# Attention rope scores as two stacked fp32r passes, VectorE mask, unrotated rope projections, and the first scores moved

### What is the reference?

```python
q = (rmsnorm(c_q, g_cq) @ w_uq).reshape(B, S, 8, 128 + 64)
q_nope, q_pe = jnp.split(q, [128], axis=-1)
q = jnp.concatenate([q_nope, apply_rope(q_pe, cos, sin)], axis=-1)
kv = (rmsnorm(c_kv, g_ckv) @ w_ukv).reshape(B, S, 8, 128 + 128)
k_nope, v = jnp.split(kv, [128], axis=-1)
k_pe = apply_rope(k_rope[:, :, None, :], cos, sin)      # one rotary key for all heads
k = jnp.concatenate([k_nope, jnp.broadcast_to(k_pe, (B, S, 8, 64))], axis=-1)
# blocks of 128 queries; mask: key chunk (64) <= query chunk
s = jnp.einsum('bqhd,bkhd->bhqk', qb, k) * scale
s = jnp.where(mask, s, -jnp.inf)
o = jnp.einsum('bhqk,bkhv->bqhv', softmax(s), v)

def apply_rope(x, cos, sin):
    x1, x2 = jnp.split(x, 2, axis=-1)
    return jnp.concatenate([x1 * c - x2 * s, x1 * s + x2 * c], axis=-1)
```

### What does the change do?

The second, half-swapped copies of the key and query rope weights go, with their products. VectorE now makes the swap by reading the product's bank in four pieces of 32 partitions. GpSimd takes the difference of the two parts. Query ropes are stored as a top in 64 partitions and a remainder in the other 64 (`qps`), the key's top and remainder each in both halves (`kps_hi`, `kps_lo`), so that two fp32r passes over 128 partitions replace the float32 product over 64. VectorE writes the mask's value over the masked quarter of each diagonal block instead of TensorE's one-row product. The tiles' order changes, and exponentials and the next head's scores wait for parts of a head. The first head's scores stand ahead of the last four value products. The diff without the changes of memory layout, semaphore declarations and constant masks:

```diff
@@ -386,8 +385,10 @@
 
 
         s_bank = [(1, 384), (2, 0), (1, 0), (0, 0)]
-        s_order = [0, 2, 3, 1]
-        s_ready = [2, 4, 2, 3]
+        s_order = [1, 3, 0, 2]
+        s_ready = [1, 2, 4, 4]
+        Q_BANKS = [5, 6, 7, 0, 5, 6, 7, 0, 5, 6, 7, 5]
+        N_D = len(Q_BANKS)
         p_off = [0, 128, 384, 768]
         t_bank = [(3, 0), (4, 0), (5, 0), (4, 384)]
         t_off = [0, 512, 896, 1152]
@@ -416,7 +417,7 @@
             for i in range(len(pieces)):
                 sp.dma_start(piece(i), pieces[i]).then_inc(piece_in[i], 16)
 
-            sp.wait_ge(piece_used, 1)
+            sp.wait_ge(qkD_mm, N_D)
             for n in range(N_UNITS):
                 if n >= 3:
 
...
@@ -529,25 +526,20 @@
             arrived(pool, PC_C + 1)
             kr = piece(PC_C + 1)[:, :, P:P + ROPE]
             for r in range(2):
-                pool.tensor_copy(wkr[:, :, 0, ROPE * r:ROPE * (r + 1)], kr).then_inc(wkr_ok, 1)
-                pool.tensor_copy(wkr[:, :, 1, ROPE * r:ROPE * r + HR], kr[:, :, HR:ROPE]).then_inc(wkr_ok, 1)
-                pool.tensor_copy(wkr[:, :, 1, ROPE * r + HR:ROPE * (r + 1)], kr[:, :, 0:HR]).then_inc(wkr_ok, 1)
+                pool.tensor_copy(wkr[:, :, ROPE * r:ROPE * (r + 1)], kr).then_inc(wkr_ok, 1)
 
             for half in range(2):
                 arrived(pool, PC_UQ + half)
-                if half:
-
-                    pool.wait_ge(qkD_mm, 4)
                 wq = piece(PC_UQ + half).rearrange("p k (h c) -> p k h c", c=QW)[:, :, :, NOPE:QW]
-                pool.tensor_copy(wpe[:, 0], wq).then_inc(wpe_ok, 1)
-                pool.tensor_copy(wpe[:, 1, :, :, 0:HR], wq[:, :, :, HR:ROPE]).then_inc(wpe_ok, 1)
-                pool.tensor_copy(wpe[:, 1, :, :, HR:ROPE], wq[:, :, :, 0:HR]).then_inc(wpe_ok, 1)
-                if half == 0:
-                    pool.wait_ge(kr_mul, 2)
-                    pool.tensor_tensor(kpe[:], ropeA[:], ropeB[:], ALU.add).then_inc(kpe_ok, 1)
-                for j in range(2 * half, 2 * half + 2):
-                    pool.wait_ge(qkD_sb, 2 * j + 2)
-                    pool.tensor_tensor(qpe[:, j], ropeA[:], ropeB[:], ALU.add).then_inc(pe_add, 1)
+                pool.tensor_copy(wpe[half][:], wq).then_inc(wpe_ok, 1)
+
+            for s in range(5):
+                if s == 0:
+                    pool.wait_ge(kr_mul, 1)
+                else:
+                    pool.wait_ge(qkD_sb, s)
+                past(pool, rope_lo, s - 1)
+                pool.tensor_tensor(turned_v[s % 2][:], turn_c[s % 2][:], turn_s[s % 2][:], ALU.subtract).then_inc(pe_add, 1)
 
             pool.wait_ge(o_sb, NH)
             pool.iota(aid_less[:], pattern=[[S, 2], [P, NT]], base=-EMPTY, channel_multiplier=1,
@@ -708,13 +700,21 @@
                 act.activation(uq_hi[half][:], nope(piece(PC_UQ + half)), ACT.Copy).then_inc(w_top, 1)
 
             def wpe_top(half):
-                act.wait_ge(wpe_ok, 3 * half + 3)
-
-                if half == 0:
-                    act.wait_ge(kr_mm, 2)
-                else:
-                    act.wait_ge(qkD_mm, 4)
-                act.activation(wpe_hi[:], wpe[:], ACT.Copy).then_inc(w_top, 1)
+                act.wait_ge(wpe_ok, half + 1)
+
+                if half:
+                    act.wait_ge(kr_mm, 1)
+                act.activation(wpe_hi[half][:], wpe[half][:], ACT.Copy).then_inc(w_top, 1)
+
+            def rope_top(s):
+                act.wait_ge(pe_add, s + 1)
+                if s == 0:
+                    act.activation(kps_hi[:], turned_v[0][:], ACT.Copy).then_inc(rope_hi, 1)
+                    return
+                for r in range(2):
+                    c = slice(ROPE * r, ROPE * (r + 1))
+                    ins = act.activation(qps[c, 2 * (s - 1) + r], turned_v[s % 2][c], ACT.Copy)
+                ins.then_inc(rope_hi, 1)
 
             uq_top(0)
             def c_square(c):
...
@@ -744,6 +744,7 @@
             for c in range(3, 5):
                 c_top(c)
             wpe_top(0)
+            rope_top(0)
 
             for a in range(16):
                 act.wait_ge(qkA_mm, a + 1)
@@ -751,21 +752,24 @@
                 act.activation(dst, bank[1 + a % 4][:], ACT.Copy).then_inc(qkA_sb, 1)
                 if a == 1:
                     uq_top(1)
-                if a == 4:
+                if a == 2:
                     wpe_top(1)
+                if a in (5, 6, 9, 10):
+                    rope_top((5, 6, 9, 10).index(a) + 1)
                 if a in (5, 6):
                     arrived(act, PC_UKV)
                     act.activation(ukv_hi[:, a - 5], piece(PC_UKV)[:, a - 5], ACT.Copy).then_inc(w_top, 1)
 
             def softmax_exp(hd):
-                for i in range(NT):
-
-                    if i == 0:
-                        act.wait_ge(s_neg, hd + 1)
+                for n, i in enumerate(s_order):
+
+                    if n % 2 == 0:
+                        act.wait_ge(s_neg, 2 * hd + n // 2 + 1)
+                    if n == 0:
                         past(act, pt_mm, hd - 1)
                     act.activation(pr[hd % 2][:, p_off[i]:p_off[i] + P * (i + 1)], scores(i), ACT.Exp,
-                                   bias=mx[:, hd % 2, i:i + 1], scale=SCALE,
-                                   accum_out=rs[:, hd % 2, i:i + 1]).then_inc(s_exp, 1)
+                                   bias=mx[:, hd % 2, n:n + 1], scale=SCALE,
+                                   accum_out=rs[:, hd % 2, n:n + 1]).then_inc(s_exp, 1)
 
             def probs_out(hd):
                 act.wait_ge(pt_mm, hd + 1)
@@ -788,7 +792,7 @@
 
                     act.wait_ge(*unit_read[n - 2])
                 else:
-                    act.wait_ge(piece_used, 1)
+                    act.wait_ge(qkD_mm, N_D)
                 act.activation(unit_view(unit_hi[n % 2], n), unit_view(unit_raw[n % 3], n), ACT.Copy)\
                     .then_inc(unit_top, 1)
 
@@ -1068,7 +1072,25 @@
                 weight_rest(W_UQ + 2 * half, nope(rest_of(PC_UQ + half)), nope(piece(PC_UQ + half)), uq_hi[half][:])
 
             def wpe_rest(half):
-                weight_rest(W_UQ + 2 * half + 1, wpe_lo[:], wpe[:], wpe_hi[:])
+                weight_rest(W_UQ + 2 * half + 1, wpe_lo[half][:], wpe[half][:], wpe_hi[half][:])
+
+            def rope_parts(s, b):
+                past(dve, pe_add, s - 1)
+                dve.tensor_tensor(turn_c[s % 2][:], bank[b][:], cosT[:], ALU.mult)
+                for q in range(4):
+                    o, n = slice(HR * q, HR * (q + 1)), slice(HR * (q ^ 1), HR * ((q ^ 1) + 1))
+                    ins = dve.tensor_tensor(turn_s[s % 2][o], bank[b][n], sinT[n], ALU.mult)
+                return ins
+
+            def rope_rest(s):
+                dve.wait_ge(rope_hi, s + 1)
+                if s == 0:
+                    dve.tensor_tensor(kps_lo[:], turned_v[0][:], kps_hi[:].bitcast(F32), ALU.subtract).then_inc(rope_lo, 1)
+                    return
+                for r in range(2):
+                    c, o, hd = slice(ROPE * r, ROPE * (r + 1)), slice(ROPE * (1 - r), ROPE * (2 - r)), 2 * (s - 1) + r
+                    ins = dve.tensor_tensor(qps[o, hd], turned_v[s % 2][c], qps[c, hd].bitcast(F32), ALU.subtract)
+                ins.then_inc(rope_lo, 1)
 
 
             for t in range(NT):
@@ -1096,11 +1118,11 @@
                 dve.wait_ge(ss_mm, n + 1)
                 dve.tensor_scalar(rbc[:, n], bank[5 + n][:], 1.0 / (QL, KVL)[n], None, ALU.mult).then_inc(mean_ok, 1)
                 dve.wait_ge(root_ok, n + 1)
-                invert((ropeA, ropeB)[n][:], rbc[:, n], scratch)
+                invert((turn_c, turn_s)[n][0][:], rbc[:, n], scratch)
 
             def c_scale(c):
                 g = gcq[:, c:c + 1] if c < 3 else gckv[:, c - 3:c - 2]
-                dve.scalar_tensor_tensor(cT[:, c], cT[:, c], g, (ropeA if c < 3 else ropeB)[:], ALU.mult, ALU.mult)\
+                dve.scalar_tensor_tensor(cT[:, c], cT[:, c], g, (turn_c if c < 3 else turn_s)[0][:], ALU.mult, ALU.mult)\
                     .then_inc(cT_ok, 1)
 
             def c_rest(c):
@@ -1127,47 +1149,53 @@
 
             dve.wait_ge(rope_in, 32)
             dve.wait_ge(kr_mm, 1)
-            dve.tensor_tensor(ropeA[:], bank[7][:], cosT[:], ALU.mult).then_inc(kr_mul, 1)
-            dve.wait_ge(kr_mm, 2)
-            dve.tensor_tensor(ropeB[:], bank[0][:], sinT[:], ALU.mult).then_inc(kr_mul, 1)
+            rope_parts(0, 7).then_inc(kr_mul, 1)
 
             dve.wait_ge(ws_sb, 3)
             dve.memset(wsT[CHUNK:P, :, 0:CHUNK], 0.0).then_inc(ws_zero, 1)
             uq_rest(1)
-            DB = [5, 6, 7, 0]
-            for d in range(16):
+            wpe_rest(1)
+            rope_rest(0)
+
+            def value_out(n):
+                dve.wait_ge(qkD_mm, n + 5)
+                t, q = n // 2, n % 2
+                dve.tensor_copy(vv[:, t, 4 * q:4 * q + 4].rearrange("p h v -> p (h v)"), bank[Q_BANKS[n + 4]][:])\
+                    .then_inc(qkD_sb, 1)
+
+            for d in range(4):
```

(141 more changed lines are left out.)

### What does the profiler show before the change?

One profiled execution on the slowest core, in us unless ns is written; L12 is line 12 of the kernel. 1 busy time (PEld: TensorE's weight loads), 2 busy tenths in 40 slices (PEclk: granted clock), 3 DMA queues, 4 the chain that ended last, 5 costly groups with the idle time before them and its releaser, 6 DMA issues.

```text
span 1323.6 us, 15788 instructions
## 1 busy us (share of the span) xinstructions
PE 1230.4 (93%) x5704; PEld 939.5 (71%) x5704; DVE 838.5 (63%) x956; ACT 751.5 (57%) x890; POOL 469.2 (35%) x317
## 2 busy tenths in 40 slices
PE   2999899999999999998679999999999999999386
PEld 1777455788888888887357777777777777777265
DVE  4463224323333252434669999999999999999564
ACT  4232234521233232223448999999999999999434
POOL 2011000000000040100027778877877778775000
PEclk9999779999999999999879999999999999999689
DMA  9000201122223324362459999999999999998411
GB/s 346 20 1 0 96 0 33 64 96 96 96 96 96 96 69 154 112 247 80 174 205 374 386 378 386 378 383 384 390 391 388 381 385 378 391 385 345 162 80 48
DMA packets 91175, 283.52 MB, mean 214 GB/s; under 512 B 17408, under 2 KB 51200, under 8 KB 65408
## 3 DMA queue, kind: packets, MB, share of 16 engines
q1 hardware_dynamic: 71536, 263.73, 52.0%
q10 hardware_dynamic: 9200, 10.83, 2.4%
q0 software_dynamic: 10400, 8.42, 2.2%
HBM read 285.29 MB, written 23.33 MB: 233 GB/s over the span
## 4 chain that ended last, share of the span: by engine, by line
PE 88%; DVE 6%; ACT 3%; issue 1%; ACTq 1%; DMA 1%; POOL 0%; SPq 0%; POOLq 0%; DVEq 0%
PE bank L1543 18%; PE bank L1545 17%; PE bank L1544 17%; PE bank L1858 9%; PE bank L1862 9%; PE bank L1849 5%; PE bank L1870 4%; PE bank L1649 2%; PE bank L1648 2%; PE bank L1668 1%; PE bank L1537 1%; PE bank L1760 1%; PE bank L1660 1%; DMA y<-y_rows 1%; PE bank L1652 1%
## 5 line engine op out<-in xcount | busy, mean ns | idle before, releaser
L1315 DVE TENSOR_TENSOR gu_lo<-gu,gu_hi 128x2048 fp32r<-128x2048 f32 x130 | 292.2, 2288 | 36.3 <-ACT gu_hi L895 36.1
L895 ACT ACTIVATE gu_hi<-gu 128x2048 fp32r<-128x2048 f32 x130 | 241.8, 1910 | 0.0
L1177 DVE TENSOR_TENSOR unit_lo<-unit_raw,unit_hi 128x2048 fp32r<-128x2048 f32 (+1 forms) x36 | 80.3, 2231 | 152.9 <-ACT unit_hi L792 152.8
L588 POOL DMA_INDIRECT xg<-m_rows,idx_x x65 | 132.8, 2043 | 72.3 <-PE bank L1849 68.9
L1321 DVE TENSOR_TENSOR dn_lo<-dn,dn_hi 128x2048 fp32r<-128x2048 f32 x65 | 148.3, 2282 | 1.1 <-ACT dn_hi L930 1.1
L1858 PE MATMUL bank<-gu_hi,xs 128*128 128x512 f32 x520 | 137.1, 406 | 5.8 <-issue 4.6
L792 ACT ACTIVATE unit_hi<-unit_raw 128x2048 fp32r<-128x2048 f32 (+1 forms) x36 | 65.5, 1821 | 127.7 <-PE bank L1545 118.0
L1862 PE MATMUL bank<-gu_lo,xs 128*128 128x512 f32 x520 | 128.4, 389 | 0.0
L596 POOL COPY idx_y<-tabs 64x1 int32 (+1 forms) x65 | 124.3, 1913 | 0.0
L930 ACT ACTIVATE dn_hi<-dn 128x2048 fp32r<-128x2048 f32 x65 | 124.1, 1910 | 0.0
L582 POOL COPY idx_x<-toks 64x1 int32 (+1 forms) x65 | 106.2, 1634 | 25.2 <-DVE toks L1387 25.2
(11 more groups left out here) (326 smaller groups left out, 2355.8 us busy)
## 6 DMA issues: line engine op xcount, KB each, us to landing
gu<-in_w_e_gate_dram SPq DMA_DIRECT2D x65, 1024.0 KB, 8.7
gu<-in_w_e_up_dram SPq DMA_DIRECT2D x65, 1024.0 KB, 11.3
dn<-in_w_e_down_dram SPq DMA_DIRECT2D x65, 1024.0 KB, 6.8
unit_raw<-in_w_in_dram SPq DMA_DIRECT2D x20, 1024.0 KB, 4.9
unit_raw<-in_w_gproj_dram SPq DMA_DIRECT2D x8, 768.0 KB, 4.5
unit_raw<-in_w_mla_o_dram SPq DMA_DIRECT2D x4, 1024.0 KB, 4.5
unit_raw<-in_w_out_dram SPq DMA_DIRECT2D x4, 1024.0 KB, 4.8
wpg<-in_w_ple_gate_dram SPq DMA_DIRECT2D x4, 1024.0 KB, 11.0
```

Of the source, the lines that this page charges most:

```text
L588: pool.indirect_dma_start(out=xg[b][0:CAP, :], out_offset=None, in_=m_dram[:, :], in_offset=bass.IndirectOffsetOnAxis(ap=idx_x[b][:], axis=0),
L895: act.activation(gu_hi[b][:, :, c].rearrange("p r k n -> p r (k n)"), gu[u][:, :, c].rearrange("p r k n -> p r (k n)"), ACT.Copy).then_inc ...
L1315: dve.tensor_tensor(*(m[:, :, c].rearrange("p r k n -> p r (k n)") for m in (gu_lo[u], gu[u])), gu_hi[u % 2][:, :, c].rearrange("p r k n - ...
```

### What were the times without the change?

| what | value |
|---|---|
| median of three runs | 1325.03 us |
| the profiled execution's own time / its span | 1325.33 us / 1323.6 us |
| mean granted clock of TensorE | 0.962 |
| busy share PE / DVE / ACT / POOL | 93% / 63% / 57% / 35% |
| share of the chain that ended last: PE / DVE / ACT | 88% / 6% / 3% |
| 110 to 120 us: PE busy, granted clock | 6.93 of 10 us, 0.84 |
| 140 to 150 us: PE busy, granted clock | 6.81 of 10 us, 1.00 |
| 150 to 160, 160 to 170 us: granted clock | 0.54, 0.50 |
| 190 to 200 us: busy PE / DVE / ACT | 10.00 / 3.52 / 5.74 us |
| PE's wait for the key and value weights' remainder (DVE) | 3.1 us, once |

### Did it help?

New time over old: 0.9639, so faster.

The changed kernel takes 1276.21 us (median of four, 1274.80 to 1277.49) beside 1324.78 us for the kernel before: 48.6 us less, ratio 0.9639 with a 95% interval of 0.9619 to 0.9659. The profiled execution's span fell from 1323.6 to 1275.7 us. Both traces place the gain ahead of the next stage's first product, which starts at 192.27 us instead of 239.63 us: 47.4 us. What comes behind moved as a block.

The account below looks back on a forecast made before the run. TensorE was taken to set the time in both changed parts, except where it waits. Savings of 6 (keys sooner), 3 (hole), 18 (heads) and 14 us (clock) make 41, less 3: 38 us, so 1287 us, range 1274 to 1303.

Parts of the forecast that it names:

- the saving per head: Attention loop: eight stacked rope passes replace 2.9 us of rope and 0.9 us of masks, saving 2.2 us per head, 18 us in all.
- what fills the hole between the first score sets: Between the first two score sets: the last value projections fill TensorE's 3 us idle, and some 14 us of slow clock come back.
- what holds up the projections: Projections: VectorE's rope pieces and weight remainders make TensorE wait 6 us instead of 3, and another 4 us for query weights.
- The estimate of 1.6 us for the eight stacked passes: Attention loop, per head: eight stacked rope passes take about 1.6 us, the short ones bound by their weight loads.
- the 3 us of hole: Between the first two score sets: TensorE idles 3 us, which the last value projections would fill.
- the 14 us of slow clock: Behind the hole, until 183 us: about 33 us of work at half speed would take 17, so some 14 us more come back.
- the 6 reckoned: Projections: TensorE waits 6 us instead of 3 for VectorE's rope products and the remainders of the key and value weights.
- 4 us of waiting for the query weights: Projections, before the key and value weights: TensorE waits another 4 us for the query weights.
- 3 us for the slow clock and the longer way to the first exponentials together: Deduction: 3 us for slow clock behind the longer wait in the projections and the longer way to the first exponentials.
- The strongest way to the other side: VectorE's rope pieces and GpSimd's sums stall the keys over 20 us, clock low through most of attention: 1330 us.

### Why was the prediction right on the time, and wrong in three steps?

The prediction was 1287 us, between 1274 and 1303; the kernel took 1276.21 us. Its forecast saving of 38 us compares with 48.6 us. The three steps are the saving per head, what fills the hole between the first score sets, and what holds up the projections. The runs split the measured saving into three parts that add up to it:

| part | how it was measured | us |
|---|---|---|
| products of 64 rows and of one row left the score tiles | with rope over 64 rows and the one-row mask put back into the changed kernel 1294.67 us, against 1276.21 | 18.5 |
| holes between score sets and the half clock behind them | the same with the first scores behind all value projections and the waits by whole heads (exponentials for all four maxima, the next scores for all four exponentials) put back too 1312.04 us, against 1294.67 | 17.4 |
| the rest: fewer rope passes, fewer projections, a lighter start, another order of tiles | 1324.73 us for the kernel before, against 1312.04 | 12.7 |

The split depends on its order. Beside the changed kernel, waits by whole heads and late first scores alone cost 11.0 us (1287.24 us) and the two kinds of product of few rows alone 18.5; together they cost 35.8, so 6.3 us need both. Whichever goes first, the rows are the larger part.

**Main cause.** The largest part is one that the prediction hardly saw: each score tile alternated between products of 128 rows, 64 rows and one row, and each change of the number of rows cost TensorE about 0.2 us, on whichever product came next. At such a change the weight load did not start early under the product before it: with 64-row rope it started 0.07 us before that product's end by the profile, in the changed kernel 0.38 us before. Whether the 0.2 us is this load or something else that TensorE does at such a change, no run separates. With the mask's one-row product put back alone the kernel took 1286.46 us, with the two rope passes over 64 rows alone 1287.82 us, though the latter does half the arithmetic in the same columns. The head's pitch went from 6.69 to 8.26 and 8.15 us, 0.20 and 0.18 us for each of 8 changes. The stacking pays not only by two passes instead of four, but by making every product in the tile 128 rows deep. The Trainium skill, "TensorE: Matmul & The Clock Gate", section "The mechanism", says that TensorE pulls a weight load ahead of running products when it targets a row group that does not conflict, or the background weight buffer. The trace agrees for neighbours of equal rows, whose loads stay hidden, and shows the 0.2 us where 128 and 64 rows, which share rows, meet (8.15 us a head instead of 6.69).

**Saving per head: 2.2 us forecast, 3.29 measured** (9.98 to 6.69 us). The step counted the rope's float32 products and the masks as removed and the float32 product of 128 features as unchanged. That product of 512 columns had stepped at 1.05 us, and 0.2 us of it belonged to the mask before it: four passes of 512 columns are 0.85 us at 2.4 GHz. The estimate of 1.6 us for the eight stacked passes "bound by their weight loads" was also too high; streaming them is 1.07 us, and the tiles run within some 0.4 us per head of pure streaming. The term came to 18 us and should have been 26 (3.29 us, eight times); most of the 10.6 us by which the forecast saving fell short is this.

**What fills the hole.** The prediction gave the 3 us of hole and the 14 us of slow clock to the first scores standing ahead of the last value projections. The size was near, 17.4 us with the waits in every head, but the cause was wrong, so that it was near is luck. With the first scores put back behind all value projections, and nothing else, the kernel took 1275.97 us, no difference. It is the waits by parts of a head: with them alone made by whole heads it took 1285.12 us, and with the scores behind as well 1287.24 us. Waits by whole heads open a wait in every head (pitch 7.19 us instead of 6.69) and, with the scores behind, one of 3.6 us behind the first scores. The move is not without effect where these waits stand: in the kernel before, the move alone brought 1316.89 us, 7.8 us less than the 1324.73 us beside it. Finer waits alone in the kernel before were not run.

**The slow clock.** In the kernel before the granted clock was 0.50, the lower level of 1.2 GHz, until 183 us, behind holes of 1.0 and 2.9 us. A hole alone does not do that: with products of 128 rows behind a hole of 3.6 us, the half clock lasted a few us. Products of few rows alone do not do it either: without a hole the clock was 1.00 but for one window of 10 us at 0.83. Both together brought 0.50 back for near 28 us, through a window in which TensorE's record was busy for 10.00 of 10 us. Whether it takes the products of 64 rows or those of one row was not separated. The prediction had the loss right (14 us) and named only the hole. The Trainium skill, "TensorE: Matmul & The Clock Gate", section "What's actually happening", holds that the array's clock is at half by default and that activity releases it. The traces agree in part. The clock fell to 0.50 behind holes and came back while TensorE worked, as behind the hole of 3.6 us. But with the products of few rows and the hole together it stayed at 0.50 from 160 to 170 us, though TensorE was recorded as busy throughout.

**Projections.** The keys started 4.2 us sooner, 6 were forecast, though 13.8 us of products went. The step was right in kind: VectorE pays for the swap, since four products over 32 partitions take 0.69 us each like one over 128. TensorE waited 5.2 us for the key and value weights, near the 6 reckoned. Ahead of it 4 us of waiting for the query weights were reckoned and 5.0 came, besides 1.8 us ahead of the first query products, where it had been 0.8. Behind each of the two waits TensorE went at the half clock for near 6 us, which cost near 3 us each time (in the kernel before it was one wait and 4 us at the half clock); the prediction had 3 us for the slow clock and the longer way to the first exponentials together. Of the wait for the query weights the cause was missed: not the remainders in VectorE's queue but the order on ScalarE. In the chain of the kernel after:

```profile
85.45 1.30 POOL turned_v L542
86.92 0.40 issue
87.31 1.06 ACT qn L752 x2
88.38 1.38 ACT uq_hi L700
89.78 1.77 DVE piece_lo L1059
91.59 0.80 PE bank L1573
92.39 0.43 PE bank L1574
```

ScalarE's queue held the key rope's top ahead of the first query drain, and that top waits for VectorE's five products and GpSimd's difference. The drains and the next weights stood behind it, and TensorE came back at the half clock (0.43 us a pass, where a pass is 0.23). With that one instruction put behind the top of the second half of the query weights the kernel took 1270.91 us, 5.3 us less: this wait fell from 5.0 to 1.8 us and the clock stayed at 1.00 behind it, while the wait for the key and value weights grew to 7.2 us.

The strongest way to the other side, a stall of the projections over 20 us with the clock low through the attention, did not occur; the two stalls were 5.0 and 5.2 us, and the clock recovered by 120 us.

Left open: what of the last 12.7 us belongs to which part was not run. From the trace, two rope passes less are 1280 columns twice per head, 1.07 us, 8.5 us in all, and the 4.2 us until the keys make up the rest; this is argued only.

### What carries over to other kernels?

Count the changes of contraction rows in a tight loop of TensorE: each cost 0.2 us here, more than the streaming of a short product, so padding or stacking to equal rows, and a mask written by another engine, can pay more than the passes they save. Compare a product's step with its columns over the clock; what is left over may belong to its neighbour. Before moving work into a hole, try finer waits around it: here, beside finer waits, moving the work added nothing, though without them it gained 8 us. A wait that lowers the clock costs more than its length: with a wait cut from 5.0 to 1.8 us and another longer by 2.0 us, the kernel gained 5.3 us.

### What did the runs show of the hardware that was not expected?

- A product came about 0.2 us later when its rows differed from those of the product before (128 and 64, or 128 and 1), also for a change back: a head took 6.69 us with no such change, 8.15 and 8.26 with eight. Float32 beside fp32r of equal rows cost nothing that can be seen (1.32 us for a tile whose columns take 1.28).
- The half clock (1.2 GHz) lasted a few us behind a hole of 3.6 us when products of 128 rows followed, and near 28 us behind one of 3.3 us when products of 128, 64 and one row followed in turns.
